# Second half's FFN down projections: rounded weight tile against rounded and residual input in one 512-column product

## Chip, cores and metric
One core of one Trainium2 chip. The metric is the device time of one execution in microseconds. The kernel before takes 2387.88 us (median of three runs, 2387.2 to 2388.28).

## What is computed
The reference runs two blocks of two layers each over 256 tokens of width 1024. Only the FFNs of the second block are touched:

```python
def swiglu_2(x, w_in, w_out):
    gate, up = jnp.split(x @ w_in, 2, axis=-1)
    return (jax.nn.silu(gate) * up) @ w_out
...
    for i in range(DEPTH):
        h = x + 0.5 * swiglu_2(rms_norm_2(x, norm_ffn1[i]), w_ffn1_in[i], w_ffn1_out[i])
        ...
        h = h + 0.5 * swiglu_2(rms_norm_2(h, norm_ffn2[i]), w_ffn2_in[i], w_ffn2_out[i])
```

w_in is 1024 x 5632, so there are four such FFNs in the second half of the kernel, each with 22 weight blocks of 1024 x 256 for `x @ w_in` (the kernel's helper calls that side "down").

## The kernel before, in words
**Number format.** A product in float32 is made from float32r parts. A weight block arrives by DMA in `raw` (1 MB, ring of RAW = 4), ScalarE rounds it to `whi` (split_hi, L458), and VectorE subtracts to get the residual `wlo` (split_lo, L1021). The input is held as `u_hi` and `u_lo` likewise. Each product is then three: whi·u_hi, whi·u_lo, wlo·u_hi (mm3, L1824); TensorE reloads its 128x128 weight tile for each.

**A block on TensorE.** a_block waits until wlo of the block is there (lo_ready) and until the PSUM bank has been emptied (bank_evac, two banks in turn, both in `ab`), and then issues 2 output tiles x 8 input tiles x 3 = 48 products of 256 columns, and raises blk_done. ffn_a does a first_block (it follows the input as it comes, tile by tile; behind it stand the squares, L2072, which sum the RMS norm), one static block, and a loop of five times four blocks. Call the 22 blocks 0 to 21.

**ScalarE and VectorE** go through the same blocks in pairs (a gate block and an up block), in a loop of five times two pairs and one static pair, each in a fixed order. ScalarE in ffn2_pair: round the weight block that is two ahead (AHEAD = 2), wait for the scaled gate, Silu (L642), round the next block, wait for the product, round it to h_hi (L646). VectorE: wait for the gate block, multiply it by rstd out of PSUM into `gated` (L1077; this empties the bank), split_lo of two ahead, wait for the up block and for POOL, multiply (L1082; this empties the other bank), split_lo, h_lo (L1086). POOL multiplies Silu's result by rstd (L432). ScalarE needs a table for Silu, and each round of its loop holds two table loads: one ahead of the first activation of the round (in this loop that is L458, the rounding) and one ahead of Silu.

The first half's ffn_pair is built differently: there ScalarE begins a pair by waiting for the finished block (done), and rounds two ahead after that:

```python
                done(n + 2 * k, it)
                split_hi(n + 2 * k + AHEAD, it)
                nc.scalar.activation(gated, v2(ab[:, b, :]), ACT.Silu).then_inc(bank_evac[b], 1)
```

SyncE reloads a slot of `raw` when the block in it is done (L380). After block 21, 11 "up" blocks (w_out) follow with 48 products of 256 columns each; their splits run freely, two ahead. The norm ahead of the FFN (norm2) ends with a Sqrt on ScalarE (L635), which waits for the squares, and a reciprocal on VectorE.

Of the kernel before, what the change touches and what calls it, by code (L numbers as in the profile page):

```python
# [19 lines left out]
F32R = mybir.dt.float32r  # L20
I32 = mybir.dt.int32
ALU = mybir.AluOpType
ACT = mybir.ActivationFunctionType
# [3 lines left out]
P = 128  # L27
T = 256
D = 1024
DM = D // P  # L30
# [6 lines left out]
RAW = 4  # L37
# [54 lines left out]
def build(nc, xT, xn, lnrows, gaterows, stream, start, mods, params, wbd, wa2, pT, pos, masks, onehot, rb, toep, outT):  # L92
    with ExitStack() as ctx:
        def sb(name, shape, dt=F32):
            return ctx.enter_context(nc.sbuf_tensor(name, shape, dt))
# [4 lines left out]
        def sem(name):  # L100
            return ctx.enter_context(nc.semaphore(name))
# [3 lines left out]
        wlo = nc.alloc_sbuf_tensor_at("wlo", [P, RAW, BLK], F32R, offset=RING_AT)  # L105
        whi = sb("whi", [P, RAW, BLK], F32R)
        x = sb("x", [P, DM, T])
        u_hi = sb("u_hi", [P, DM, T], F32R)
        u_lo = sb("u_lo", [P, DM, T], F32R)
        h_hi = sb("h_hi", [P, 2 * PAIRS, T], F32R)  # L110
        h_lo = sb("h_lo", [P, 2 * PAIRS, T], F32R)
        sc = sb("sc", [P, 44, T])
        gated = sc[:, 40:42, :]
        prod = sc[:, 42:44, :]
        modmem = sb("modmem", [P, MODRING, D])
# [12 lines left out]
        rstd = sb("rstd", [P, 2, T])  # L128
# [9 lines left out]
        def col(name, i=0, n=1):  # L138
            return par[:, AT[name][0] + i:AT[name][0] + i + n]

        ident = col("ident", 0, 128)
        meanones = mean_r[:].bitcast(F32)
# [9 lines left out]
        acc = ps("acc", [P, 4, 512])  # L152
        ab = ps("ab", [P, 2, 512])
        mb = ps("mb", [P, 2, 512])
        acc8 = acc[:].rearrange("p b (m t) -> p (b m) t", m=2)

        def v2(bank):
            return bank.rearrange("p (m t) -> p m t", m=2)
# [88 lines left out]
        x_ready = sem("x_ready")  # L247
        rinv_ready = sem("rinv_ready")
        silu_ready = sem("silu_ready")
        g2_ready = sem("g2_ready")  # L250
        rcol_ps = sem("rcol_ps")
        rcol_ready = sem("rcol_ready")
        scaled = sem("scaled")
        csig_ready = sem("csig_ready")
        act_chain = sem("act_chain")
        dve_chain = sem("dve_chain")
        pool_chain = sem("pool_chain")
        small_in = sem("small_in")
        wbd_in = sem("wbd_in")

# [96 lines left out]
        def at(n, it, per=RAW):  # L357

            return n if it is None else it * per + n
# [81 lines left out]
        def _(act):  # L441
# [11 lines left out]
            def split_hi(n, it=None):  # L453

                if n >= NBLK:
                    return
                act.wait_ge(raw_ready[n % RAW], at(16 * (n // RAW + 1), it, 16))
                nc.scalar.activation(whi[:, n % RAW, :], raw[:, n % RAW, :], ACT.Copy).then_inc(hi_ready, 1)  # L458
# [149 lines left out]
            def norm2(l, which):  # L608

                gc = AT["norms2"][0] + 16 * which + 8 * l  # L610

                def lead(q):
                    act.wait_ge(x_ready, cnt["x"] + q + 1)
                    for m in (2 * q, 2 * q + 1):
                        ins = nc.scalar.activation(u_hi[:, m, :], x[:, m, :], ACT.Copy, scale=par[:, gc + m:gc + m + 1])
                    ins.then_inc(uhi_ready, 1)

                def square(q):
                    nc.scalar.activation(sc[:, Z + 2 * q:Z + 2 * q + 2, :], x[:, 2 * q:2 * q + 2, :],
                                         ACT.Square).then_inc(sq_ready, 1)  # L620

                lead(0)
                if (l, which) != (0, 0):
                    catch_up()
                lead(1)
                square(0)
                square(1)
                lead(2)
                square(2)
                lead(3)  # L630
                square(3)
                cnt["x"] += 4
                cnt["var"] += 1
                act.wait_ge(var_ready, cnt["var"])
                nc.scalar.activation(rstd[:, 0, :], mb[:, 1, 0:T], ACT.Sqrt, bias=col("eps6")).then_inc(std_ready, 1)  # L635

            def ffn2_pair(n, k, j, it):

                b = (a[0] + 2 * k) % 2
                split_hi(n + 2 * k + AHEAD, it)  # L640
                act.wait_ge(bank_evac[b], at((a[0] + 2 * k) // 2 + 1, it, 2))
                nc.scalar.activation(gated, gated, ACT.Silu).then_inc(silu_ready, 1)  # L642
                split_hi(n + 2 * k + 1 + AHEAD, it)
                act.wait_ge(bank_evac[1 - b], at((a[0] + 2 * k + 1) // 2 + 1, it, 2))
                o = bass.ds(at(2 * j, it, 4), 2)
                nc.scalar.activation(h_hi[:, o, :], prod, ACT.Copy).then_inc(hhi_ready, 1)  # L646

# [356 lines left out]
        def _(dve):  # L1004
# [19 lines left out]
            def done(n, it=None):  # L1024
                dve.wait_ge(blk_done, at(n - START + 1, it))
# [46 lines left out]

            def ffn2_pair(n, k, j, it):

                b = (a[0] + 2 * k) % 2
                done(n + 2 * k, it)
                nc.vector.tensor_tensor(gated, v2(ab[:, b, :]), rstd[:, 0, :].unsqueeze(1).broadcast_to([P, 2, T]),  # L1077
                                        ALU.mult).then_inc(bank_evac[b], 1)
                split_lo(n + 2 * k + AHEAD, it)
                done(n + 2 * k + 1, it)  # L1080
                dve.wait_ge(g2_ready, at(cnt["g2"] + k + 1, it, 2))
                nc.vector.tensor_tensor(prod, gated, v2(ab[:, 1 - b, :]), ALU.mult).then_inc(bank_evac[1 - b], 1)  # L1082
                split_lo(n + 2 * k + 1 + AHEAD, it)
                dve.wait_ge(hhi_ready, at(cnt["hhi"] + k + 1, it, 2))
                o = bass.ds(at(2 * j, it, 4), 2)
                nc.vector.tensor_tensor(h_lo[:, o, :], prod, h_hi[:, o, :].bitcast(F32), ALU.subtract)\  # L1086
                    .then_inc(h_ready, 1)

                dve.wait_ge(h_ready, at(cnt["hhi"] + k + 1, it, 2))
# [722 lines left out]
        def _(pe):  # L1812
# [15 lines left out]
            def split_ready(n, it=None):  # L1828
                pe.wait_ge(lo_ready, at(n + 1, it))

            def a_block(n, an, it=None, ms=(0, 1)):
# [9 lines left out]
                                  u_hi[:, k, :], u_lo[:, k, :], k == 0, k == DM - 1)  # L1841
                ins.then_inc(blk_done, 1)

            def own_block(bank):

                n = g[0]
                split_ready(n)
                wh = whi[:, n % RAW, :].rearrange("p (k c) -> p k c", k=DM)
                wl = wlo[:, n % RAW, :].rearrange("p (k c) -> p k c", k=DM)
                for m in range(2):  # L1850
                    for k in range(DM):
                        ins = mm3(bank[:, m * T:m * T + T], wh[:, k, m * P:m * P + P], wl[:, k, m * P:m * P + P],
                                  u_hi[:, k, :], u_lo[:, k, :], k == 0, k == DM - 1)
                ins.then_inc(blk_done, 1)
                g[0] += 1
# [152 lines left out]
            def ffn_a(behind=None):  # L2008
                first_block()
                if behind is not None:  # L2010
                    behind()
                a_static(1)
                with pe.Fori(0, 5) as it:
                    for j in range(RAW):
                        a_block(g[0] + j, a[0] + j, it)
                g[0] += 20
                a[0] += 20
# [10 lines left out]
                pe.wait_ge(h_ready, cnt["h"])  # L2028
                d_last(FFN_B - 2)

            def ffn2(behind):
                ffn_a(behind)

                pe.wait_ge(h_ready, cnt["h"] + 1)
                b_block(g[0], h_hi, h_lo, 0, None, True)
                with pe.Fori(0, 2) as it:
                    for j in range(RAW):
                        pe.wait_ge(h_ready, at(cnt["h"] + 2 + j, it))
                        b_block(g[0] + 1 + j, h_hi, h_lo, 2 + 2 * j, it)
                g[0] += 9  # L2040
                cnt["h"] += FFN_B
                pe.wait_ge(h_ready, cnt["h"])
                b_last(g[0], h_hi, h_lo, 18)
                g[0] += 2
# [19 lines left out]
                pe.wait_ge(n0_ready, 2 * n + 2)  # L2064
                turn(1, range(4, 8))

            def squares():

                cnt["sq"] += 1
                pe.wait_ge(sqsum_ready, cnt["sq"])  # L2070
                for m in range(2):
                    ins = nc.tensor.matmul(mb[:, 1, 0:T], meanones, sc[:, Z + m, :], start=(m == 0), stop=(m == 1))  # L2072
                ins.then_inc(var_ready, 1)

            def spread_bias():
# [215 lines left out]

            def window(l):
                first_block()
                squares()
                a_static(2)

                pe.wait_ge(rinv_ready, 4 * l + 2)
# [49 lines left out]

            def extra(l):
                first_block()
                squares()  # L2350
                a_static(3)
                pe.wait_ge(plo_ready, l + 1)
                b_static(h_hi, h_lo, 1)
# [18 lines left out]
                ffn(2 * l + 1, spread_bias if l == 1 else None)  # L2372
                norm1(3 * l + 2)
            for l in range(DEPTH):
                ffn2(squares)
                window(l)
                ffn2(squares)
                extra(l)


# [160 lines left out]
```

## Time and profile before

| | |
|---|---|
| median of three runs | 2387.88 us |
| the profiled execution, its own time | 2389.0 us |
| its span, first to last instruction | 2386.9 us |
| mean granted TensorE clock | 0.984 of 2.4 GHz |
| TensorE busy | 2273.7 us, 95% |
| VectorE, ScalarE, GpSimd busy | 1664.8, 1190.5, 230.3 us |
| DMA | 471.53 MB, 198 GB/s |

Matmul records overlap, because one is still draining while the next has begun: the time that a product takes of a stream is the distance between two starts, not the length of one. A releaser in brackets is what ended the idle time before an instruction.

### The profile page before, as it was taken

To read this page: it belongs to the slowest core of one execution; us is meant where nothing else is said; L and a number is where in the kernel's file an instruction comes from. 1 tells how busy PE (TensorE), PEld (TensorE's weight loads), DVE (VectorE), ACT (ScalarE), POOL (GpSimd) and SP (SyncE) were. 2 spreads that over 40 slices of the span, in tenths; PEclk is the share of its full clock that TensorE was granted. 3 is DMA by queue.
4 is the path that set the end of the run, shared out by engine and by line. 5 is a ranking of instruction groups with operands and counts; after the bars stand their busy time and mean duration, and the time that the engine had idled before them with its cause. 6 is when DMAs were issued, how large, how long until landed. Compare 5 with 4: busy or idle time off the path is not lost.

```text
span 2386.9 us, 40650 instructions
## 1 busy us (share of the span) xinstructions
PE 2273.7 (95%) x16788; PEld 2152.9 (90%) x16788; DVE 1664.8 (70%) x1725; ACT 1190.5 (50%) x1213; POOL 230.3 (10%) x199
## 2 busy tenths in 40 slices
PE   4999889999999989999999999999999999999999
PEld 4997888799889877899799997999999999799999
DVE  5997786786689976855655569865565546996555
ACT  2443555455455445455355455665355435465534
POOL 0122000010111300000022000012001200001200
PEclk9999999999999999999999999999999999999999
DMA  8996433586569752555545543444545454244453
GB/s 346 352 354 227 164 131 124 204 326 252 196 244 362 283 203 78 197 192 177 185 177 191 177 159 106 159 177 176 187 171 172 181 179 162 102 159 177 176 186 136
DMA packets 75936, 471.53 MB, mean 198 GB/s; under 512 B 8707, under 2 KB 8963, under 8 KB 27580
## 3 DMA queue, kind: packets, MB, share of 16 engines
q1 hardware_dynamic: 53136, 383.80, 44.1%
q0 software_dynamic: 18976, 68.71, 7.8%
q10 hardware_dynamic: 3724, 17.56, 1.9%
q8 instruction: 78, 1.28, 0.2%
q14 instruction: 22, 0.18, 0.0%
HBM read 468.97 MB, written 1.06 MB: 197 GB/s over the span
## 4 chain that ended last, share of the span: by engine, by line
PE 77%; DVE 12%; ACT 6%; DMA 4%; issue 2%; ACTq 0%; DVEq 0%; SPq 0%
PE ab L1824 49%; PE acc L1824 13%; PE acc L1946 9%; DVE wlo L1021 3%; ACT whi L458 2%; DMA raw<-stream 2%; PE mb L2183 1%; DMA par<-params 1%; DVE sc L1635 1%; DMA modmem<-mods 1%; DVE sc L1106 1%; PE acc L2211 1%; PE mb L1824 0%; DVE rstd L1225 0%; DVE x L1222 0%
## 5 line engine op out<-in xcount | busy, mean ns | idle before, releaser
L1824 PE MATMUL ab<-u_hi,whi 128*128 128x256 f32 x3664 | 1053.2, 287 | 26.6 <-DVE u_lo L1203 11.7
L1824 PE MATMUL ab<-u_lo,whi 128*128 128x256 f32 x3664 | 1044.3, 285 | 0.0
L1824 PE MATMUL ab<-u_hi,wlo 128*128 128x256 f32 x3664 | 1043.7, 285 | 0.0
L1021 DVE TENSOR_TENSOR wlo<-raw,whi 128x2048 fp32r<-128x2048 f32 x361 | 826.8, 2292 | 297.3 <-ACT whi L458 295.7
L458 ACT ACTIVATE whi<-raw 128x2048 fp32r<-128x2048 f32 x361 | 688.9, 1910 | 474.1 <-DMA raw<-stream 302.8
L1824 PEld LDWEIGHTS ab<-u_hi,whi 128*128 128x128 f32 x3664 | 710.7, 194 | 42.6 <-issue 28.6
L1824 PEld LDWEIGHTS ab<-u_lo,whi 128*128 128x128 f32 x3664 | 711.2, 194 | 0.3
L1824 PEld LDWEIGHTS ab<-u_hi,wlo 128*128 128x128 f32 x3664 | 710.9, 194 | 0.0
L1824 PE MATMUL acc<-h_hi,whi 128*128 128x256 f32 (+1 forms) x1032 | 293.4, 284 | 4.2 <-ACT sc L835 1.6
L1824 PE MATMUL acc<-h_lo,whi 128*128 128x256 f32 (+1 forms) x1032 | 292.0, 283 | 0.0
L1824 PE MATMUL acc<-h_hi,wlo 128*128 128x256 f32 (+1 forms) x1032 | 292.0, 283 | 0.0
L432 POOL TENSOR_TENSOR sc<-sc,rstd 128x512 f32<-128x512 f32 x44 | 110.1, 2502 | 987.5 <-ACT sc L642 987.5
L1824 PEld LDWEIGHTS acc<-h_hi,whi 128*128 128x128 f32 x1032 | 198.0, 192 | 5.9 <-DVE h_lo L1719 1.9
L1824 PEld LDWEIGHTS acc<-h_lo,whi 128*128 128x128 f32 x1032 | 198.1, 192 | 0.1
L1824 PEld LDWEIGHTS acc<-h_hi,wlo 128*128 128x128 f32 x1032 | 198.0, 192 | 0.0
L1106 DVE SCALAR_TENSOR_TENSOR sc<-modmem,cact,sc 128x1024 f32 (+1 forms) x112 | 152.3, 1360 | 7.6 <-DVE h_lo L1068 2.7
L1946 PE MATMUL acc<-whi,h_hi 128*128 128x512 f32 x448 | 148.6, 396 | 0.8 <-DVE wlo L1021 0.7
L1946 PE MATMUL acc<-wlo,h_hi 128*128 128x512 f32 x448 | 147.7, 394 | 0.0
L1946 PE MATMUL acc<-whi,h_lo 128*128 128x512 f32 x448 | 147.2, 393 | 0.0
L413 POOL DMA_DIRECT2D modmem<-mods x128 | 68.2, 534 | 812.2 <-DVE sc L1103 578.5
L1082 DVE TENSOR_TENSOR sc<-sc,ab 128x512 f32<-128x512 f32 x44 | 30.3, 688 | 121.7 <-PE ab L1824 118.2
L1946 PEld LDWEIGHTS acc<-whi,h_hi 128*128 128x128 f32 x448 | 85.3, 192 | 19.3 <-issue 1.7
(330 smaller groups left out, 2062.7 us busy)
## 6 DMA issues: line engine op xcount, KB each, us to landing
raw<-stream SPq DMA_DIRECT2D x365, 1024.0 KB, 4.8
modmem<-mods POOLq DMA_DIRECT2D x128, 512.0 KB, 6.1
sc<-lnrows ACTq DMA_DIRECT2D x5, 1024.0 KB, 4.8
sc<-start ACTq DMA_DIRECT2D x4, 1024.0 KB, 16.4
gateb<-gaterows ACTq DMA_DIRECT2D x6, 512.0 KB, 3.8
hank<-toep POOLq DMA_DIRECT2D x8, 192.0 KB, 3.8
x<-xT ACTq DMA_DIRECT2D x1, 1024.0 KB, 31.2
x<-xn ACTq DMA_DIRECT2D x1, 1024.0 KB, 4.8
```

The lines of the kernel that those rows point to most:

```text
L413: pool.dma_start(modmem[:, i % MODRING, :], mods[i]).then_inc(mod_in[i % MODRING], 16)
L432: nc.gpsimd.tensor_tensor(gated, gated, r, ALU.mult).then_inc(g2_ready, 1)
L458: nc.scalar.activation(whi[:, n % RAW, :], raw[:, n % RAW, :], ACT.Copy).then_inc(hi_ready, 1)
L1021: nc.vector.tensor_tensor(wlo[:, n % RAW, :], raw[:, n % RAW, :], whi[:, n % RAW, :].bitcast(F32), ALU.subtract).then_inc(lo_ready, 1)
L1082: nc.vector.tensor_tensor(prod, gated, v2(ab[:, 1 - b, :]), ALU.mult).then_inc(bank_evac[1 - b], 1)
L1106: nc.vector.scalar_tensor_tensor(out=out, in0=part, scalar=cact[:, k:k + 1], in1=out, op0=ALU.mult, op1=ALU.add).then_inc(mod_done, 1)
L1635: ins = nc.vector.scalar_tensor_tensor(out=sc[:, 28 + c, :], in0=cpad[:, c, t:t + T], scalar=w, in1=sc[:, 28 + c, :], op0=ALU.mult, op1=AL ...
L1824: ins = nc.tensor.matmul(out, l, r, start=first and i == 0, stop=last and i == 2, skip_group_check=True)
L1946: ins = nc.tensor.matmul(acc[:, 2 * t + c, :], l, w[:, k, 512 * c:512 * c + 512], start=first and k == 0 and w is wh and l is hh, stop=las ...
L2183: ins = nc.tensor.matmul(mb[:, k % 2, o:o + w], l, r, start=(c == 0), stop=(c == len(terms) - 1), skip_group_check=True)
L2211: ins = nc.tensor.matmul(out, v(h, kt), turned(k)[:, kt * T:kt * T + T], start=(kt == 0), stop=(kt == 1))
```

## The change
In the four FFNs of the second half, each block on TensorE is 16 pairs of products instead of 16 triples: whi against a 512-column operand made of u_hi and u_lo (256 columns each), written to 512 columns of a PSUM bank, and wlo against u_hi (256 columns), added to the first 256. A block now takes two whole banks (`ab` for even blocks, `mb` for odd ones), one for each output tile. Its halves must be added when the result is taken: ScalarE waits for the block and copies the second half to SBUF, VectorE adds the first half to it, and the multiplications by rstd and by the gate follow, now from SBUF. ScalarE's rounding of the block two ahead stands behind that wait and that copy. The squares behind the first block go to a bank of `acc`, since `mb` is in use.

```diff
-        u_hi = sb("u_hi", [P, DM, T], F32R)
-        u_lo = sb("u_lo", [P, DM, T], F32R)
+        uu = sb("uu", [P, 2, DM, T], F32R)
+        u_hi, u_lo = uu[:, 0], uu[:, 1]
...
+        spare_lo = sc[:, 12:16, :].rearrange("p (a m) t -> p a m t", a=2)
...
+        def wide(an):
+
+            return ab if an % 2 == 0 else mb
+
+        def part_hi(an):
+
+            return wide(an)[:, :, 0:T]
+
+        def part_lo(an):
+
+            return wide(an)[:, :, T:2 * T]
...
@@ ScalarE, norm2 and ffn2_pair
-                nc.scalar.activation(rstd[:, 0, :], mb[:, 1, 0:T], ACT.Sqrt, bias=col("eps6")).then_inc(std_ready, 1)
+                var = mb[:, 1, 0:T] if which % 2 else acc[:, 3, 0:T]
+                nc.scalar.activation(rstd[:, 0, :], var, ACT.Sqrt, bias=col("eps6")).then_inc(std_ready, 1)
...
-                b = (a[0] + 2 * k) % 2
+                b = a[0] + 2 * k
+                done(n + 2 * k, it)
+                nc.scalar.activation(spare_lo[:, 0], part_lo(b), ACT.Copy).then_inc(ylo_ready, 1)
                 split_hi(n + 2 * k + AHEAD, it)
-                act.wait_ge(bank_evac[b], at((a[0] + 2 * k) // 2 + 1, it, 2))
+                act.wait_ge(bank_evac[b % 2], at(b // 2 + 1, it, 2))
                 nc.scalar.activation(gated, gated, ACT.Silu).then_inc(silu_ready, 1)
+                done(n + 2 * k + 1, it)
+                nc.scalar.activation(spare_lo[:, 1], part_lo(b + 1), ACT.Copy).then_inc(ylo_ready, 1)
                 split_hi(n + 2 * k + 1 + AHEAD, it)
...
@@ VectorE, ffn2_pair
-                b = (a[0] + 2 * k) % 2
-                done(n + 2 * k, it)
-                nc.vector.tensor_tensor(gated, v2(ab[:, b, :]), rstd[:, 0, :].unsqueeze(1).broadcast_to([P, 2, T]),
-                                        ALU.mult).then_inc(bank_evac[b], 1)
+                b = a[0] + 2 * k
+                dve.wait_ge(ylo_ready, at(2 * cnt["g2"] + 2 * k + 1, it, 4))
+                nc.vector.tensor_tensor(gated, part_hi(b), spare_lo[:, 0], ALU.add).then_inc(sum_made, 1)
+                dve.wait_ge(sum_made, at(2 * cnt["g2"] + 2 * k + 1, it, 4))
+                nc.vector.tensor_tensor(gated, gated, rstd[:, 0, :].unsqueeze(1).broadcast_to([P, 2, T]),
+                                        ALU.mult).then_inc(bank_evac[b % 2], 1)
                 split_lo(n + 2 * k + AHEAD, it)
-                done(n + 2 * k + 1, it)
+                dve.wait_ge(ylo_ready, at(2 * cnt["g2"] + 2 * k + 2, it, 4))
+                nc.vector.tensor_tensor(spare_lo[:, 1], part_hi(b + 1), spare_lo[:, 1], ALU.add)\
+                    .then_inc(sum_made, 1)
+                dve.wait_ge(sum_made, at(2 * cnt["g2"] + 2 * k + 2, it, 4))
                 dve.wait_ge(g2_ready, at(cnt["g2"] + k + 1, it, 2))
-                nc.vector.tensor_tensor(prod, gated, v2(ab[:, 1 - b, :]), ALU.mult).then_inc(bank_evac[1 - b], 1)
+                nc.vector.tensor_tensor(prod, gated, spare_lo[:, 1], ALU.mult)\
+                    .then_inc(bank_evac[(b + 1) % 2], 1)
...
@@ TensorE
+            def wide_block(n, an, it=None, first=False):
+
+                split_ready(n, it)
+                pe.wait_ge(bank_evac[an % 2], at(an // 2, it, 2))
...
+                bank = wide(an)
+                for k, m in ([(k, m) for k in range(DM) for m in range(2)] if first else
+                             [(k, m) for m in range(2) for k in range(DM)]):
+                    if first and (k % 2, m) == (0, 0):
+                        pe.wait_ge(u_ready, cnt["u"] + k // 2 + 1)
+                    nc.tensor.matmul(bank[:, m, :].rearrange("p (a t) -> p a t", a=2), wh[:, k, m * P:m * P + P], uu[:, :, k, :],
+                                     start=k == 0, stop=k == DM - 1, skip_group_check=True)
+                    ins = nc.tensor.matmul(bank[:, m, 0:T], wl[:, k, m * P:m * P + P], u_hi[:, k, :],
+                                           start=False, stop=k == DM - 1, skip_group_check=True)
+                ins.then_inc(blk_done, 1)
...
-            def ffn2(behind):
-                ffn_a(behind)
+            def ffn2():
+                wide_block(g[0], a[0], None, True)
+                cnt["u"] += 4
+                squares(acc[:, 3, 0:T])
+                wide_block(g[0] + 1, a[0] + 1)
+                g[0] += 2
+                a[0] += 2
+                with pe.Fori(0, 5) as it:
+                    for j in range(RAW):
+                        wide_block(g[0] + j, a[0] + j, it)
+                g[0] += 20
+                a[0] += 20
```

## Rows read from the trace of the kernel before

**Rows 1.** The page: busy time by engine, and shares of the chain that ended last.
```profile
PE 2273.7 (95%) x16788; PEld 2152.9 (90%) x16788; DVE 1664.8 (70%) x1725; ACT 1190.5 (50%) x1213; POOL 230.3 (10%) x199
...
PE 77%; DVE 12%; ACT 6%; DMA 4%; issue 2%; ACTq 0%; DVEq 0%; SPq 0%
```

**Rows 2.** Chain that ended last, first FFN of the second half: start, length, what.
```profile
1194.56 1.93 ACT whi L458
...
1196.51 2.30 DVE wlo L1021
...
1198.94 113.17 PE ab L1824 x941
```

**Rows 3.** Costliest groups: TensorE's products of down blocks (count; busy, mean ns).
```profile
L1824 PE MATMUL ab<-u_hi,whi 128*128 128x256 f32 x3664 | 1053.2, 287 | 26.6 <-DVE u_lo L1203 11.7
```

**Rows 4.** Timeline, TensorE, second half: first products of block 3 and block 4 (start, length).
```profile
1204.79 0.28 PE L1824 MATMUL ab<-u_hi,whi 128*128 128x256 f32 x1
...
1210.55 0.28 PE L1824 MATMUL ab<-u_hi,whi 128*128 128x256 f32 x1
```

**Rows 5.** Timeline, TensorE, first half's up blocks with 512 columns (products merged in pairs).
```profile
1129.26 0.62 PE L1946 MATMUL acc<-whi,h_hi 128*128 128x512 f32 x2
...
1130.62 0.39 PE L1946 MATMUL acc<-whi,h_hi 128*128 128x512 f32 x1
```

**Rows 6.** Timeline, ScalarE, second half: one loop round's head, and the next one's.
```profile
1212.31 1.28 ACT L458 ACT_TABLE_LOAD   x1
...
1215.53 1.28 ACT L642 ACT_TABLE_LOAD   x1
...
1235.35 1.28 ACT L458 ACT_TABLE_LOAD   x1
```

**Rows 7.** Timeline, VectorE, second half, beside blocks 3 and 4.
```profile
1205.06 0.69 DVE L1077 TENSOR_TENSOR sc<-ab,rstd 128x512 f32<-128x512 f32 x1 [1.58 <-PE ab L1824]
1205.66 2.28 DVE L1021 TENSOR_TENSOR wlo<-raw,whi 128x2048 fp32r<-128x2048 f32 x1
1210.84 0.69 DVE L1082 TENSOR_TENSOR sc<-sc,ab 128x512 f32<-128x512 f32 x1 [2.89 <-PE ab L1824]
```

**Rows 8.** Timeline, ScalarE, first half: a loop round's first pair.
```profile
1085.91 1.28 ACT L458 ACT_TABLE_LOAD   x1 [4.28 <-PE ab L1824]
1087.21 1.91 ACT L458 ACTIVATE whi<-raw 128x2048 fp32r<-128x2048 f32 x1
...
1090.43 0.60 ACT L489 ACTIVATE sc<-ab 128x512 f32<-128x512 f32 x1
1090.92 1.91 ACT L458 ACTIVATE whi<-raw 128x2048 fp32r<-128x2048 f32 x1
```

**Rows 9.** Timeline, VectorE, the same pair.
```profile
1089.15 2.29 DVE L1021 TENSOR_TENSOR wlo<-raw,whi 128x2048 fp32r<-128x2048 f32 x1 [5.49 <-ACT whi L458]
```

**Rows 10.** Timeline, TensorE, the block behind it: its first two products, and the last before.
```profile
1091.28 0.28 PE L1824 MATMUL ab<-u_hi,wlo 128*128 128x256 f32 x1
1091.57 0.38 PE L1824 MATMUL ab<-u_hi,whi 128*128 128x256 f32 x1
1091.79 0.28 PE L1824 MATMUL ab<-u_lo,whi 128*128 128x256 f32 x1
```

**Rows 11.** Timeline, POOL, second half: the multiplication by rstd, two of 44.
```profile
1198.51 1.44 POOL L432 TENSOR_TENSOR sc<-sc,rstd 128x512 f32<-128x512 f32 x1 [8.23 <-ACT sc L642]
1206.49 2.60 POOL L432 TENSOR_TENSOR sc<-sc,rstd 128x512 f32<-128x512 f32 x1 [6.54 <-ACT sc L642]
```

**Rows 12.** DMA issues of the page: KB each, us to landing.
```profile
raw<-stream SPq DMA_DIRECT2D x365, 1024.0 KB, 4.8
```

**Rows 13.** Timeline, ScalarE, first FFN of the second half, behind the Sqrt.
```profile
1193.27 1.28 ACT L458 ACT_TABLE_LOAD   x1
```

**Rows 14.** Timeline, TensorE, third FFN of the second half: squares, and a product of block 1.
```profile
1791.80 1.13 PE L2072 MATMUL mb<-sc,mean_r 128*128 128x256 f32 x4 [2.16 <-DVE sc L1305]
...
1795.47 0.41 PE L1824 MATMUL ab<-u_lo,whi 128*128 128x256 f32 x1
```

More of the change, by code:

```diff
@@ L249, in build @@
         silu_ready = sem("silu_ready")
+        ylo_ready = sem("ylo_ready")
+        sum_made = sem("sum_made")
         g2_ready = sem("g2_ready")
@@ L252, in build @@
         rcol_ready = sem("rcol_ready")
-        scaled = sem("scaled")
         csig_ready = sem("csig_ready")
@@ L256, in build @@
         dve_chain = sem("dve_chain")
-        pool_chain = sem("pool_chain")
         small_in = sem("small_in")
@@ L634, in norm2 @@
                 act.wait_ge(var_ready, cnt["var"])
-                nc.scalar.activation(rstd[:, 0, :], mb[:, 1, 0:T], ACT.Sqrt, bias=col("eps6")).then_inc(std_ready, 1)
+                var = mb[:, 1, 0:T] if which % 2 else acc[:, 3, 0:T]
+                nc.scalar.activation(rstd[:, 0, :], var, ACT.Sqrt, bias=col("eps6")).then_inc(std_ready, 1)
             def ffn2_pair(n, k, j, it):
-                b = (a[0] + 2 * k) % 2
+                b = a[0] + 2 * k
+                done(n + 2 * k, it)
+                nc.scalar.activation(spare_lo[:, 0], part_lo(b), ACT.Copy).then_inc(ylo_ready, 1)
                 split_hi(n + 2 * k + AHEAD, it)
-                act.wait_ge(bank_evac[b], at((a[0] + 2 * k) // 2 + 1, it, 2))
+                act.wait_ge(bank_evac[b % 2], at(b // 2 + 1, it, 2))
                 nc.scalar.activation(gated, gated, ACT.Silu).then_inc(silu_ready, 1)
+                done(n + 2 * k + 1, it)
+                nc.scalar.activation(spare_lo[:, 1], part_lo(b + 1), ACT.Copy).then_inc(ylo_ready, 1)
                 split_hi(n + 2 * k + 1 + AHEAD, it)
-                act.wait_ge(bank_evac[1 - b], at((a[0] + 2 * k + 1) // 2 + 1, it, 2))
+                act.wait_ge(bank_evac[(b + 1) % 2], at((b + 1) // 2 + 1, it, 2))
                 o = bass.ds(at(2 * j, it, 4), 2)
@@ L1842, in a_block @@
                 ins.then_inc(blk_done, 1)
+            def wide_block(n, an, it=None, first=False):
+                split_ready(n, it)
+                pe.wait_ge(bank_evac[an % 2], at(an // 2, it, 2))
+                wh = whi[:, n % RAW, :].rearrange("p (k c) -> p k c", k=DM)
+                wl = wlo[:, n % RAW, :].rearrange("p (k c) -> p k c", k=DM)
+                bank = wide(an)
[8 more added lines that the diff above has]
+                ins.then_inc(blk_done, 1)
             def own_block(bank):
@@ L2065, in norm1, with squares @@
                 turn(1, range(4, 8))
-            def squares():
+            def squares(out):
                 cnt["sq"] += 1
@@ L2071, in squares @@
                 for m in range(2):
-                    ins = nc.tensor.matmul(mb[:, 1, 0:T], meanones, sc[:, Z + m, :], start=(m == 0), stop=(m == 1))
+                    ins = nc.tensor.matmul(out, meanones, sc[:, Z + m, :], start=(m == 0), stop=(m == 1))
                 ins.then_inc(var_ready, 1)
@@ L2293, in window @@
                 first_block()
-                squares()
+                squares(mb[:, 1, 0:T])
                 a_static(2)
@@ L2349, in extra @@
                 first_block()
-                squares()
+                squares(mb[:, 1, 0:T])
                 a_static(3)
@@ L2374, in _ @@
             for l in range(DEPTH):
-                ffn2(squares)
+                ffn2()
                 window(l)
-                ffn2(squares)
+                ffn2()
                 extra(l)
```

## The prediction
> **What bounds the kernel now.** The page first [rows 1]: TensorE is busy 95% of the span and carries 77% of the chain that ended last, VectorE 12%, ScalarE 6%. So TensorE's time is what a change must save. The chain of waits through the first touched FFN says it more sharply [rows 2]: from 1198.94 to the end of the FFN's down part it is TensorE alone, 113.17 us; only ahead of it do one rounding (1.93 us) and one subtraction (2.30) stand in it. Hence in these stages a shorter block is worth its full length, as long as ScalarE and VectorE deliver the split weights in time; whether they still do decides this case.
>
> A product of 256 columns has records of some 287 ns [rows 3], but these overlap. Between the first product of block 3 and that of block 4 lie 1210.55 - 1204.79 = 5.76 us for 48 products, so **120 ns each**, without a pause [rows 4]. A round of four blocks takes 1235.35 - 1212.31 = 23.04 us = 4 x 5.76 [rows 6]: nothing in the loop stalls.
>
> **TensorE's part.** Removed per tile pair: three products of 256 columns. Added: one of 512 and one of 256. The trace has 512-column products, each with its own weight load, in the first half: from 1129.26 to 1130.62 six of them start, 1.36 / 6 = **226.7 ns** each [rows 5]. The pair should take 226.7 + 120 = 346.7 ns instead of 360, since only one fixed cost of some 13 ns goes; the columns stay 768. A block then takes 16 x 346.7 = **5.547 us**, 0.213 less. No row shows a stream that alternates the two widths. Bounds: above, 3 x 120 = 360 ns (no gain); below, 1.5 x 226.7 = 340 (cost by column at the wide rate). I take the sum of the two rows, the nearest. Of 88 blocks, blocks 0 and 1 of each FFN hide behind the norm (below); the other 80 give -17.0 us.
>
> The Trainium skill, TensorE: Matmul & The Clock Gate, section Back-to-back issue gap, gives an isolated gap of N / 2.4 + 2.5 ns; an estimate by it is 16 x (215.8 + 109.2) = 5.20 us for a block after and 5.24 before, a gain of 0.04. The trace's 5.76 for the block before speaks against its small fixed part.
>
> **The new wait on ScalarE.** Before, ScalarE rounded the block two ahead whenever it had arrived. Now `done` of block n stands first, then the copy of the second half, then the rounding of n + 2, VectorE's subtraction, and TensorE needs the result when block n + 1 ends, one block later. The first half already has such an order, and gives the links:
> - end of a block to the waiting engine: block 3 starts at 1204.79, VectorE at 1205.06 [rows 4, 7]: 0.27;
> - the copy out of PSUM, to the start of the next activation: as Silu's 1090.43 to 1090.92 [rows 8], 0.49, taken as 0.48;
> - rounding 1.91, and start of the subtraction: 1087.21 to 1089.15 [rows 8, 9]: 1.94;
> - subtraction 2.29, and from its end at 1091.44 to TensorE at 1091.57 [rows 9, 10]: 0.13.
>
> Sum 0.27 + 0.48 + 1.94 + 2.29 + 0.13 = 5.11 us. Block time is 5.55, so an ordinary block keeps 0.44 of cover. VectorE's two new operations (add, then multiply out of SBUF, 0.69 each as L1077 [rows 7]) end 0.27 + 0.60 + 0.05 + 0.69 + 0.05 + 0.69 = 2.35 after the block, and whi is there at 2.69, so they cost nothing while that 0.34 lasts; behind it they delay the subtraction.
>
> **The table load.** Each loop round of ScalarE has two table loads of 1.28 us [rows 6]. The first stands ahead of the round's first activation. Today that is a rounding with slack behind it: free. After the change it is the copy, and it stands *behind* the wait. The first half shows just that: 1085.91, a load that began when TensorE was done, then 1.30 to the rounding [rows 8]. So in the first pair of a round the chain is 5.11 + 1.30 = **6.41 us**, against 5.55: TensorE stalls 0.86 before block 2 of the round. A restart loses another 0.10: after 1091.57 the next product starts 0.22 later instead of 0.12 [rows 10]. Check: the first half's chain without the copy is 6.41 - 0.48 = 5.93, 0.17 over 5.76, and TensorE there starts at 1091.57 instead of 1091.28 + 0.12 = 1091.40: 0.17. So 0.96 us for each of rounds 2 to 5, 4 x 4 = 16 times: **+15.4 us**. A round becomes 6.51 + 3 x 5.547 = 23.15 us instead of 23.04.
>
> The rest of that round holds: Silu's own table load (1.28) ends Silu at about 5.9 after the block, POOL adds 1.44 to 2.60 [rows 11], at most 8.5; the product ends at 9.3 and the subtraction for block 3 of the round at 11.5, and TensorE wants it at 6.51 + 5.55 = 12.06. That is 0.4 of cover over the worst POOL row.
>
> **The first round.** Behind the Sqrt comes a table load at 1193.27 [rows 13], then the rounding, the subtraction and TensorE at 1198.94 [rows 2]: this chain already ends last. The copy lengthens it by 0.48. The squares that start it are held by VectorE's sum in two FFNs (as at 1791.80 [rows 14]) and come some 0.05 earlier in the others. In three FFNs block 2 so starts 0.48, 0.43 and 0.43 later; in the third FFN TensorE ran at the lower of its two clocks in block 1 (0.41 us a record instead of 0.28 [rows 14]) and is itself last there: -0.14. Sum **+1.2 us**.
>
> **Costed at nothing:** 88 copies on ScalarE (half busy) and 88 more operations on VectorE outside the chains above; SyncE's reloads, issued at blk_done as before, land in 4.8 us [rows 12] and are wanted two blocks later less a rounding, over 11 us; without that cover a late load would add to each stall. SyncE and POOL pass no new step. Block 20's pair has no table load, so the up blocks behind it start on time.
>
> The Trainium skill, ScalarE: Activation LUTs, section What ACT_TABLE_LOAD costs, adds about 1.38 us of drain to each switch. The rows show 1.30 from the load's start to the next activation; an estimate by the page would add those 1.38 us to each of the 19 chains, about +26 us.
>
> **Sum:** -17.0 + 15.4 + 1.2 = -0.4 us. The profiled execution would go from 2389.0 (its span 2386.9) to 2388.6; that execution stands 1.1 above the median of 2387.88, so I give 2387.5. About 0.2%, 4.8 us, is what a measurement of this kernel can tell from no change.
>
> The balance is fine. All in all the change is 64 x block time - 356.6 + 1.2 us (per FFN four blocks in the first round and three in each of four further rounds follow the block time; the rest follows the chain), and 16 to 19 us for each us of chain. So 5 ns more per pair of products (351.7) give +4.7 us, 0.3 us more of chain +5.
>
> **Rivals.**
> - *The table load is not in the chain* (it is placed ahead of the wait, or the round needs one only at Silu). Then no round stalls: -17.0 + 1.2 = -15.8, **2372**. For: 0.44 of cover. Against: rows 8, same form of code, load behind the wait. 0.08.
> - *The wide product gains nothing* (slower): if a weight load in a stream of uneven widths keeps TensorE at 360 ns a pair, blocks stay 5.76, each table-load round stalls 6.41 - 5.76 + 0.10 = 0.75, 16 x 0.75 = 12, and the first rounds add 1.4: +13.4, **2401**. It decides from about 352 ns a pair. Against: the fixed 13 ns is the same in both rows [rows 4, 5], each with its own weight load. 0.08.
> - *The copy costs twice* (slower), because its input lies in two banks as two pieces of 256: 0.96 instead of 0.48, 19 chains x 0.48 = +9.1, ordinary chains at 5.59 just over the block time: some 2 more. **2398**. Silu's 512 lay in one bank [rows 8]. 0.06.
> - *A table load holds ScalarE for 2.7 us* where it stands behind a wait: the round's chain is 7.8, 19 chains get 1.38 more, +26: **2413**. It would have shown as a gap behind a load; it does not [rows 8]. 0.03.
>
> That the change does not do what it says can hardly be: the products are written out one by one.
>
> **Chances.** The forecast has 0.75; of that 0.66 lie within 0.2%, 0.04 below and 0.05 above. So faster 0.12, within 0.2% 0.66, slower 0.22. The range holds the forecast's own spread (pair of products within 341 to 352 ns, chain within 0.3 us) and reaches up toward the copy's case: 2381 to 2396.
>
> **What the profile after would show.** A group of 128x512 products on `ab` and on `mb`, 704 each, records near 0.39 us, starts 346.7 ns apart per pair; TensorE waiting for wlo 16 times more, for 0.8 to 0.9 us by the starts; in each round a table load behind a wait for TensorE, then the copy, then L458's rounding; a round of 23.15 us; no wait of TensorE for the copy, the adds or POOL elsewhere. It is wrong if a round has no stall, if pairs are 352 ns or more apart, if the copy takes over 0.6 us, or if TensorE stalls in every block.

## The result and the profile after

The changed kernel takes 2377.65 us (median of five, 2372.52 to 2381.47) against 2388.28 for the kernel before in the same comparison: ratio 0.9951, 95% interval 0.9938 to 0.9963. It is **faster by 10.6 us, 0.5%**, where no change and a range of 2381 to 2396 were forecast. One of the five executions of the kernel before took 2752.62 us and is left out of the ratio; without it that median is 2388.08. Run again beside the kernel before on another occasion (e0 below) the ratio was 0.9946 (0.9932 to 0.9959).

The profiled execution is the slowest of the five, 2381.47 us, span 2379.7. The page, its head, the chain by line and the new groups (to hold against [rows 1, 3]):

```profile
PE 2258.0 (95%) x15380; PEld 2072.6 (87%) x15380; DVE 1733.5 (73%) x1813; ACT 1232.8 (52%) x1301; POOL 219.3 (9%) x199
...
PE 77%; DVE 12%; ACT 6%; DMA 3%; issue 2%; ACTq 0%; SPq 0%; DVEq 0%
...
L1879 PE MATMUL ab<-uu,whi 128*128 128x512 f32 x704 | 252.0, 400 | 8.7 <-DVE uu L1323 4.9
L1879 PE MATMUL mb<-uu,whi 128*128 128x512 f32 x704 | 249.9, 398 | 0.0
L1881 PE MATMUL ab<-uu,wlo 128*128 128x256 f32 x704 | 198.4, 282 | 0.0
```

1408 products fewer on TensorE, 88 operations more on each of VectorE and ScalarE, shares of the chain as before, but for DMA (3% instead of 4%). The groups are those forecast. What was forecast and is *not* there are 16 stalls for wlo. The listing of waits (us in total, times, longest) has four on these blocks, one in each FFN's first round, where the kernel before waits too in three of the four:

```profile
PE ab L1879 <- DVE wlo L1039: 3.8, 4, 1.1
```

The timeline of ScalarE at the head of a round, first FFN, and the head of the next round:

```profile
1215.90 0.62 ACT L664 ACTIVATE h_hi<-sc 128x512 f32 x1
1216.54 1.28 ACT L655 ACT_TABLE_LOAD   x1
1219.15 0.60 ACT L655 ACTIVATE sc<-ab 128x512 f32<-128x512 f32 x1 [1.33 <-PE ab L1881]
1219.64 1.91 ACT L471 ACTIVATE whi<-raw 128x2048 fp32r<-128x2048 f32 x1
...
1238.72 1.28 ACT L655 ACT_TABLE_LOAD   x1
```

The load runs straight behind h_hi, and the wait for TensorE (1.33 us) comes *after* it: it is free. In the first half's form [rows 8] the load came after the wait. A round takes 1238.72 - 1216.54 = 22.18 us, four blocks of 5.546, with no stall. VectorE's part is hidden as forecast:

```profile
1219.78 0.69 DVE L1095 TENSOR_TENSOR sc<-ab,sc 128x512 f32<-128x512 f32 x1 [0.85 <-ACT sc L655]
1220.50 0.69 DVE L1097 TENSOR_TENSOR sc<-sc,rstd 128x512 f32<-128x512 f32 x1
1221.58 2.29 DVE L1039 TENSOR_TENSOR wlo<-raw,whi 128x2048 fp32r<-128x2048 f32 x1 [0.39 <-ACT whi L471]
```

In the third FFN, with the same order and no stall either, a round takes longer, 1835.27 - 1812.66 = 22.61 us:

```profile
1812.66 1.28 ACT L655 ACT_TABLE_LOAD   x1
...
1835.27 1.28 ACT L655 ACT_TABLE_LOAD   x1
```

A pair of products takes 22.18 / 64 = 346.6 ns in the first two FFNs and 22.61 / 64 = **353.3 ns** in the last two; call these the short and the long pair. The stretches of the loops of the first and third FFN (us, then busy time and instructions of PE, PEld, DVE, ACT, POOL; granted clock; DMA share; GB/s) show the same granted clock of 1.00 (2.4 GHz), the same traffic and TensorE busy throughout:

```profile
1202.20:1307.70 105.50, 105.50 (x609) 93.16 (x610) 75.87 (x67) 65.72 (x64) 21.25 (x10) 1.00 0.53 189
...
1798.10:1905.60 107.50, 107.49 (x608) 93.26 (x609) 75.89 (x67) 65.77 (x65) 21.21 (x10) 1.00 0.51 185
```

To see where the time came from, take from the timelines the start of the Sqrt behind each FFN's first block and that of the next norm. This holds 20 wide blocks, the up blocks and a norm, in us:

| from Sqrt to Sqrt | FFN 1 | FFN 2 | FFN 3 | FFN 4 |
|---|---|---|---|---|
| before | 191.63 | 191.63 | 192.43 | 191.63 |
| after | 189.01 | 187.85 | 190.00 | 189.99 |
| difference | -2.62 | -3.78 | -2.43 | -1.64 |

The rows for FFN 2, before and after (ScalarE's timeline):

```profile
1565.38 0.48 ACT L635 ACTIVATE rstd<-mb,par 128x256 f32<-128x256 f32 x1 [2.13 <-PE mb L2072]
1757.01 0.48 ACT L635 ACTIVATE rstd<-mb,par 128x256 f32<-128x256 f32 x1 [2.32 <-PE mb L2072]
```

```profile
1566.71 0.47 ACT L649 ACTIVATE rstd<-acc,par 128x256 f32<-128x256 f32 x1 [2.30 <-PE acc L2123]
1754.56 0.47 ACT L649 ACTIVATE rstd<-mb,par 128x256 f32<-128x256 f32 x1 [2.41 <-PE mb L2123]
```

The four differences sum to -10.5 us, close to the difference of the medians; with other draws of the short and the long pair (below) this sum would be another. The span shrank by 7.2 only, since this execution reached the first of these Sqrts 2.8 us later (1195.56 against 1192.78), after 1.2 thousand us that the change does not touch. The eleven traces of this case, in all of which this part is the same, reach it after 1187.9 to 1201.3 us. In this part TensorE's granted clock falls to 0.50 (1.2 GHz) some times for 3.4 to 10.2 us: 34 us in all in e4 and e8, which come at 1189.6 and 1187.9, and 68 us in e5, which comes at 1201.3. So these falls go with much of the spread of 5 to 10 us that executions of *either* kernel show, but not with all: before had 58 us of them and after 55, and after came later. No run tests it.

### The profile page after: what moved, and what is told of

The parts are those of the page before. It is cut to its first block, busy times and chain, and to the rows that moved or that the text cites. A ratio compares the mean times of both kernels' runs of the same rounds, so it can differ in the third digit from the quotient of the medians.

```text
span 2379.7 us, 38110 instructions
## 1 busy us (share of the span) xinstructions
PE 2258.0 (95%) x15380; PEld 2072.6 (87%) x15380; DVE 1733.5 (73%) x1813; ACT 1232.8 (52%) x1301; POOL 219.3 (9%) x199
## 4 chain that ended last, share of the span: by engine, by line
PE 77%; DVE 12%; ACT 6%; DMA 3%; issue 2%; ACTq 0%; SPq 0%; DVEq 0%
PE ab L1848 30%; PE acc L1848 13%; PE acc L1987 9%; PE ab L1879 7%; PE mb L1879 6%; DVE wlo L1039 3%; PE ab L1881 3%; PE mb L1881 3%; ACT whi L471 2%; DMA raw<-stream 2%; PE mb L2234 1%; DMA par<-params 1%; DVE sc L1659 1%; PE acc L2262 1%; DVE sc L1130 1%
## 5 line engine op out<-in xcount | busy, mean ns | idle before, releaser
L1848 PE MATMUL ab<-uu,whi 128*128 128x256 f32 x4512 | 830.4, 287 | 25.2 <-DVE uu L1227 11.7
L1848 PEld LDWEIGHTS ab<-uu,whi 128*128 128x128 f32 x4512 | 711.6, 194 | 40.1 <-issue 22.8
L1848 PE MATMUL ab<-uu,wlo 128*128 128x256 f32 x2256 | 643.2, 285 | 0.0
L1848 PEld LDWEIGHTS ab<-uu,wlo 128*128 128x128 f32 x2256 | 437.7, 194 | 0.0
L1879 PE MATMUL ab<-uu,whi 128*128 128x512 f32 x704 | 252.0, 400 | 8.7 <-DVE uu L1323 4.9
L1879 PE MATMUL mb<-uu,whi 128*128 128x512 f32 x704 | 249.9, 398 | 0.0
L1881 PE MATMUL ab<-uu,wlo 128*128 128x256 f32 x704 | 198.4, 282 | 0.0
L1881 PE MATMUL mb<-uu,wlo 128*128 128x256 f32 x704 | 197.4, 280 | 0.0
L445 POOL TENSOR_TENSOR sc<-sc,rstd 128x512 f32<-128x512 f32 x44 | 98.2, 2231 | 991.4 <-ACT sc L658 991.4
L1879 PEld LDWEIGHTS ab<-uu,whi 128*128 128x128 f32 x704 | 133.6, 190 | 42.6 <-issue 9.5
L1879 PEld LDWEIGHTS mb<-uu,whi 128*128 128x128 f32 x704 | 132.6, 188 | 31.4
```

Source lines behind the costliest of these rows:

```text
L445: nc.gpsimd.tensor_tensor(gated, gated, r, ALU.mult).then_inc(g2_ready, 1)
L1848: ins = nc.tensor.matmul(out, l, r, start=first and i == 0, stop=last and i == 2, skip_group_check=True)
L1879: nc.tensor.matmul(bank[:, m, :].rearrange("p (a t) -> p a t", a=2), wh[:, k, m * P:m * P + P], uu[:, :, k, :], start=k == 0, stop=k == DM ...
L1881: ins = nc.tensor.matmul(bank[:, m, 0:T], wl[:, k, m * P:m * P + P], u_hi[:, k, :], start=False, stop=k == DM - 1, skip_group_check=True)
```

## The experiments

Each kernel is the changed one with the edit shown. Kernels e0 to e3 shared a chip and runs of the kernel before (median 2387.34), as did e4 to e7 (2387.92); e8 had 2389.75.

**e0: no edit**, to see whether the two times of a pair belong to a place in the program.

> The changed kernel unchanged. Theory: with the granted clock at 1.00 a pair of products takes either 346.7 or 353.3 ns, and which of the two holds for a whole FFN and is drawn anew only where the clock of TensorE has fallen and risen; so FFNs of this execution show one value each, 20 blocks x 16 x 6.7 ns = 2.1 us apart per FFN, and the times of several executions spread over some 8.5 us, from about 2372 to 2381. Rival: the value belongs to the place of the FFN in the program (third and fourth 353.3, first and second 346.7), then it is the same here.

2375.39 us (2372.69 to 2378.26). Pairs: 353.3, 353.3, 346.7 and 353.3 ns in FFN 1 to 4, where the profile above had 346.7, 346.7, 353.3 and 353.3. The rival fell: the value is not tied to the place. It holds through an FFN's loop. That only a change of the clock draws it anew falls with e1.

**e1: a second wait ahead of the copy.**

```diff
                 done(n + 2 * k, it)
+                r = n + 2 * k + AHEAD
+                act.wait_ge(raw_ready[r % RAW], at(16 * (r // RAW + 1), it, 16))
                 nc.scalar.activation(spare_lo[:, 0], part_lo(b), ACT.Copy).then_inc(ylo_ready, 1)
```

> A second wait, for the weight block two ahead, stands between the wait for the finished block and the copy, in every pair. Theory: the table load runs behind a wait that is an instruction of its own, and ahead of a wait that the activation itself carries; with two waits the first becomes an instruction, the load falls behind it, the chain is 6.41 us, TensorE stalls 0.86 to 0.96 us in each round from the second on, a round is 23.15 us instead of 22.19, and the kernel is 15 us slower than the changed one: about 2393. Rival: the load is issued early whatever stands ahead of it, or 1.3 us in this chain is hidden: no change, about 2378.

2394.97 us (2391.99 to 2397.17), ratio to before 1.003 (1.0018 to 1.0042): 19.6 over e0. The instructions of the three kernels on ScalarE say why (ISA is an instruction that does nothing but wait; blk_done tells of a finished block, raw_ready of a weight block that has arrived):

```
before, first half           changed                      e1
L457 ISA [waits blk_done]    L655 ACT_TABLE_LOAD          L656 ISA [waits blk_done]
L458 ACT_TABLE_LOAD          L655 ACTIVATE                L657 ACT_TABLE_LOAD
L458 ACTIVATE                     [waits blk_done]        L657 ACTIVATE
     [waits raw_ready0]                                        [waits raw_ready1]
```

A wait that stands directly ahead of an activation is carried by it, and the load, placed ahead of the activation, is free of that wait. Only the first of two waits becomes an instruction of its own, with the load behind. The timelines of e1, ScalarE, VectorE and TensorE:

```profile
1216.28 1.28 ACT L657 ACT_TABLE_LOAD   x1 [2.81 <-PE ab L1883]
1217.57 0.60 ACT L657 ACTIVATE sc<-ab 128x512 f32<-128x512 f32 x1
1218.07 1.90 ACT L471 ACTIVATE whi<-raw 128x2048 fp32r<-128x2048 f32 x1
```

```profile
1220.00 2.29 DVE L1041 TENSOR_TENSOR wlo<-raw,whi 128x2048 fp32r<-128x2048 f32 x1 [0.38 <-ACT whi L471]
```

```profile
1216.01 0.40 PE L1881 MATMUL mb<-uu,whi 128*128 128x512 f32 x1
...
1222.43 0.49 PE L1881 MATMUL ab<-uu,whi 128*128 128x512 f32 x1 [0.61 <-DVE wlo L1041]
```

That block's predecessor began at 1216.01, so from block to block it is 6.42 us, where the prediction's chain had 6.41. Rounds take 23.17 us with the short pair and 23.48 with the long (forecast: 23.15). The four Sqrt-to-Sqrt times sum to 773.3 us against 759.5 in e0: 13.8 of the 19.6; the rest of the medians' difference is not attributed. Moreover **each restart draws the pair's time anew**, with the clock at 1.00: behind the 16 stalls and the four first rounds of this profile the pair took 346.7 ns seven times and 353.3 thirteen times.

**e2: TensorE's products as before, the take as changed.**

```diff
-                    nc.tensor.matmul(bank[:, m, :].rearrange("p (a t) -> p a t", a=2), wh[:, k, m * P:m * P + P], uu[:, :, k, :],
-                                     start=k == 0, stop=k == DM - 1, skip_group_check=True)
+                    nc.tensor.matmul(bank[:, m, 0:T], wh[:, k, m * P:m * P + P], u_hi[:, k, :],
+                                     start=k == 0, stop=False, skip_group_check=True)
+                    nc.tensor.matmul(bank[:, m, T:2 * T], wh[:, k, m * P:m * P + P], u_lo[:, k, :],
+                                     start=False, stop=k == DM - 1, skip_group_check=True)
```

> The take of the result as changed (copy, add, multiplications, two banks a block), but TensorE's products as before: 48 of 256 columns, 120 ns each. Theory: the take costs nothing in the loops and about 0.4 to 0.5 us at the first round of three or four FFNs, blocks are 5.76 us: 1 to 2 us over the kernel before, about 2390, and the executions spread as little as those of before (some 1 us). Rival: the take has a cost in the loops that the shorter block hid: rounds over 23.04 us and a time over 2393.

2389.09 us (2385.32 to 2393.03), ratio 1.0002 (0.9992 to 1.0012). Sqrt to Sqrt is 192.12 us in all four FFNs, 0.49 over 191.63: one copy in the first round, nothing in the loops. (FFN 3 of the kernel before had 192.43: there the lower clock fell into block 1 [rows 14], which it did not in e2.) The small spread that was expected did not come; the kernel before spread over 10 us in this comparison as well.

**e8: the new products alone, the take as before.** ScalarE's waits and copies and VectorE's adds are out, and the bank's first half is taken, so that the product of the rounded weights with the residual input is formed but left out of the result:

```diff
-                done(n + 2 * k, it)
-                nc.scalar.activation(spare_lo[:, 0], part_lo(b), ACT.Copy).then_inc(ylo_ready, 1)
...
-                dve.wait_ge(ylo_ready, at(2 * cnt["g2"] + 2 * k + 1, it, 4))
-                nc.vector.tensor_tensor(gated, part_hi(b), spare_lo[:, 0], ALU.add).then_inc(sum_made, 1)
-                dve.wait_ge(sum_made, at(2 * cnt["g2"] + 2 * k + 1, it, 4))
-                nc.vector.tensor_tensor(gated, gated, rstd[:, 0, :].unsqueeze(1).broadcast_to([P, 2, T]),
+                done(n + 2 * k, it)
+                nc.vector.tensor_tensor(gated, part_hi(b), rstd[:, 0, :].unsqueeze(1).broadcast_to([P, 2, T]),
```

> The new products alone: 512 and 256 columns into two banks, but the take, the waits and the order of ScalarE and VectorE of the kernel before, from the first half of each bank. It leaves out the product of the rounded weights with the residual input, which is formed and not added. Theory: this has all that the change gains (20 blocks x 16 x 13.3 or 6.7 ns, 4.3 or 2.1 us per FFN) without the 0.49 us at the first rounds, so from one Sqrt to the next an FFN with its norm takes 187.4 or 189.5 us instead of 191.6, and the kernel is some 2 us faster than the changed one: about 2374. Rival: the take costs more than e2 showed once blocks are shorter, then this is 2370 or less.

2373.59 us (2372.01 to 2373.87), as the theory had it. Sqrt to Sqrt: 187.37 us with the short pair (FFN 2), 189.55 and 189.52 with the long one (FFN 3 and 4), each 0.45 to 0.48 below the changed kernel's 187.85, 190.00 and 189.99. With e2 this splits the change: **the products give 4.3 us or 2.1 us per FFN by the draw, the take costs 0.49 once per FFN.** Two short and two long FFNs give -12.7, the take +2.0, the clock in FFN 3 of before -0.8, and a late weight block in FFN 1 (below) +1.2: -10.3 us, against the -10.5 of the table.

**e6: each copy twice**, to measure the cover.

```diff
+                nc.scalar.activation(sc[:, 8:10, :], part_lo(b), ACT.Copy)
                 nc.scalar.activation(spare_lo[:, 0], part_lo(b), ACT.Copy).then_inc(ylo_ready, 1)
```

> Each copy is made twice (the first to a place that nobody reads): 0.49 us more between the finished block and the rounding. Theory: the chain from a block's end to the next subtracted block is 0.20 + 0.49 + 1.94 + 2.29 + 0.13 = 5.05 us in the changed kernel's trace, with the second copy 5.54, just inside a block of 5.547 or 5.653: stalls of nothing to 0.1 us a block, and 0.49 us at each first round: 2377 to 2383. Rival: another wait is in that chain already (the adds on VectorE), then TensorE stalls by 0.3 us or more in each of 80 blocks: over 2400.

2382.23 us (2379.76 to 2389.18). Blocks are 5.55 to 5.75 us, now and then stalling by a hair and drawing a new pair time; first rounds 0.49 longer. Behind the first round no block stalls by 0.3 us, so the rival fell. The cover is the half microsecond computed: one copy fits into it, two fill it.

**e3 and e5: the same products in runs.** e3 issues two of 512 columns, then their two of 256; e5 eight and eight.

```diff
+                    for k, m in tiles[i:i + 2]:
+                        nc.tensor.matmul(bank[:, m, :].rearrange("p (a t) -> p a t", a=2), wh[:, k, m * P:m * P + P],
+                                         uu[:, :, k, :], start=k == 0, stop=k == DM - 1, skip_group_check=True)
+                    for k, m in tiles[i:i + 2]:
+                        ins = nc.tensor.matmul(bank[:, m, 0:T], wl[:, k, m * P:m * P + P], u_hi[:, k, :],
+                                               start=False, stop=k == DM - 1, skip_group_check=True)
```

> The same products in another order: two of 512 columns, then the two of 256 that belong to them. Theory: the 6.7 ns come with the step between the widths; with half as many steps a pair takes 346.7 or about 350 ns, the spread of the executions halves to about 4 us and the median falls by some 2 us. Rival: they belong to the 512-column product: again 346.7 and 353.3, no change in time.

> Eight products of 512 columns, then the eight of 256, in each output tile (in an FFN's first block two and two). Runs of two gave 348.3 ns a pair in every FFN, one step down and up for four products, 3.3 ns over 2 x 346.7. Theory: the extra is paid once for each step between the widths, so with runs of eight it is 3.3 ns for 16 products and a pair takes 347.1 ns, a block 5.553 us, 1.6 us less than with runs of two over 80 blocks, and no spread from it. Rival: it is paid by each product or by place: 348.3 again, or two values again.

e3: 2374.05 us (2371.64 to 2378.61); a block takes 5.573 us in every FFN, 348.3 ns a pair: one value, between the two. Its ratio, 0.9942 (0.9928 to 0.9956), cannot be told from e0's. e5: 2376.57 us (2368.61 to 2382.58), a block 5.586 us, 349.1 ns a pair, again one value, but *more* than with runs of two. So the extra is not one fixed sum for each step between widths; that theory fell. In runs of eight a wide product takes 0.230 us on average (1.84 / 8), over the 226.7 ns of [rows 5]:

```profile
1230.35 2.00 PE L1883 MATMUL ab<-uu,whi 128*128 128x512 f32 x8
1232.19 1.12 PE L1886 MATMUL ab<-uu,wlo 128*128 128x256 f32 x8
1233.14 2.00 PE L1883 MATMUL ab<-uu,whi 128*128 128x512 f32 x8
```

The single starts in this trace say where it sits. From start to start, the mean of 23 such runs in the first FFN, the eight wide products take 233, 236, 228, 233, 231, 227, 227 and 227 ns, the eight narrow ones 113, 119 and then 120 ns. The extra lies in the first five wide products behind narrow ones. In the pairs of the changed kernel it is the wide product too that differs: 230 + 117 ns in the short pair, 236 + 117 in the long one.

**e4 and e7: splits ahead of the wait and the adds** on both engines; e7 has e5's runs too.

```diff
+                split_hi(n + 2 * k + AHEAD, it)
                 done(n + 2 * k, it)
                 nc.scalar.activation(spare_lo[:, 0], part_lo(b), ACT.Copy).then_inc(ylo_ready, 1)
-                split_hi(n + 2 * k + AHEAD, it)
...
+                split_lo(n + 2 * k + AHEAD, it)
                 dve.wait_ge(ylo_ready, at(2 * cnt["g2"] + 2 * k + 1, it, 4))
                 nc.vector.tensor_tensor(gated, part_hi(b), spare_lo[:, 0], ALU.add).then_inc(sum_made, 1)
```

> ScalarE rounds the block two ahead before it waits for the finished block and copies, and VectorE subtracts before it adds: the splits run freely as in the kernel before. Theory: the loops had no stall, so nothing changes there; in the first round the copy (0.49 us) leaves the chain behind the Sqrt, which gains 0.4 to 0.5 us in each of four FFNs, 2 us in all: about 2373 to 2374. Rival: ScalarE's wait costs the changed kernel something in the loops as well (the two pair times come from it), then the pair takes 346.7 ns throughout and the gain is 4 us or more.

> e4 and e5 together. Theory: the gains add: some 2 us by the first rounds, 2 to 4 us by the pair's time: about 2371, below both kernels. Rival: the free order of the splits makes its own waits (POOL and the product come later behind the rounding), then it is no better than e5.

2452.77 us, ratio 1.0267 (1.0252 to 1.0281), and 2450.71: both theories fell. They are some 65 us over the kernel before and 75 over the changed one, where 2 (e4) and 4 to 6 us (e7) under the changed one were expected. The timelines of ScalarE and of VectorE in e4; ScalarE's runs from one round's first rounding to the next round's:

```profile
1217.73 1.91 ACT L471 ACTIVATE whi<-raw 128x2048 fp32r<-128x2048 f32 x1
...
1223.86 1.90 ACT L471 ACTIVATE whi<-raw 128x2048 fp32r<-128x2048 f32 x1
...
1229.65 0.63 ACT L664 ACTIVATE h_hi<-sc 128x512 f32 x1 [3.40 <-DVE sc L1106]
1230.19 1.90 ACT L471 ACTIVATE whi<-raw 128x2048 fp32r<-128x2048 f32 x1
...
1235.77 0.63 ACT L658 ACTIVATE sc<-sc 128x512 f32<-128x512 f32 x1 [3.20 <-DVE sc L1098]
1236.31 1.90 ACT L471 ACTIVATE whi<-raw 128x2048 fp32r<-128x2048 f32 x1
...
1244.03 1.92 ACT L471 ACTIVATE whi<-raw 128x2048 fp32r<-128x2048 f32 x1
```

```profile
1225.79 2.29 DVE L1039 TENSOR_TENSOR wlo<-raw,whi 128x2048 fp32r<-128x2048 f32 x1 [2.50 <-ACT whi L471]
1228.00 0.68 DVE L1102 TENSOR_TENSOR sc<-mb,sc 128x512 f32<-128x512 f32 x1
1228.82 0.69 DVE L1106 TENSOR_TENSOR sc<-sc 128x512 f32<-128x512 f32 x1
```

The two engines go in lock step. VectorE's add and multiplication wait behind its subtraction, which waits for the rounding, and ScalarE's next operation waits for that multiplication: rounding, subtraction, add, multiplication, Silu or h_hi, all in one row. Two blocks without a table load among them take 1236.31 - 1223.86 = 12.45 us, over the 11.1 that TensorE needs, and a whole round 1244.03 - 1217.73 = 26.30 us, over 22.18. In the changed kernel add and multiplication run *beside* the rounding. No version that computes the whole result is faster than the changed kernel beyond the intervals.

## Why the prediction was wrong, step by step

- **TensorE's part.** 346.7 ns a pair, 5.547 us a block: what the short pair gives. The term of -17.0 us was mis-sized, though, as 353.3 ns is drawn as well: inside the stated bounds of 340 to 360, but past the 352 that the prediction named as a sign of being wrong. With half of the FFNs at the long value it is -12.8 us (40 blocks x 16 x 6.6 ns = 4.2 us given back).
- **The table load.** This step failed: "After the change it is the copy, and it stands *behind* the wait". It stands ahead of it, and the +15.4 us are not there. The durations were right (6.41 us forecast, 6.42 in e1, where the load does stand behind); its place was taken from [rows 8] by likeness of the code, one `done` ahead of an activation. There, the rounding brings a wait of its own, so that `done` becomes an instruction; ahead of the copy `done` is the only wait. The code of both was there to be compared.
- **The ordinary chain.** 5.11 us forecast, 5.05 by the rows after (the copy starts 0.20 us behind the block's end, not 0.27). It held: no stall in the loops, and e6 measured the cover.
- **The first round.** 0.48 us of copy forecast, 0.49 measured by e2 in FFN 1, 2 and 4. In FFN 3 a small gain of 0.14 was forecast for a block 1 at the lower clock, and e2 has 0.31 less than before; but its block 1 ran at the higher clock, so that the sum came near the forecast there by luck.
- **Costed at nothing.** POOL, the adds, the bank waits: no stall from any. POOL's multiplications took 1.44 to 2.89 us, the upper one over the worst row of before, and still inside the cover. The reloads landed in 4.8 us in the median as forecast, but one did not, in FFN 1 (below).
- **The drain.** In e1, where it would count, the copy starts 1.29 us behind the load's start. The Trainium skill, ScalarE: Activation LUTs, section What ACT_TABLE_LOAD costs, has 1.38 us of drain on top of the load; no drain of that length shows here. The Trainium skill, ScalarE: Activation LUTs, section Step-by-step: what each stage is for (Table-load gate), says that the compiler places the load "right before this ACTIVATE"; the traces of all three kernels listed at e1 agree, and what decided here is whether the wait stands ahead of the load or is carried by the ACTIVATE behind it.

The rival that happened is the first, at 0.08: 2372, with no stall in the loops. With the long draw for half of the FFNs it gives -12.8 + 1.2 = -11.6, 2376; measured were 2377.65 and 2375.39. The forecast's own sum was near zero as the difference of two terms of 15 and 17 us, and 0.75 was too much for a case that rested on where one instruction stands.

**A loss that was in no term.** FFN 1 gained 1.2 us less than FFN 2, which has the same short pair (189.01 against 187.85), and with the long pair it takes 191.69 us in e0 and 191.03 in e8, against 190.0 and 189.5 for FFN 4. The traces show where. Ahead of the next norm ScalarE waits for a weight block's DMA, and the rounding of the norm's input stands behind it:

```profile
1371.59 1.92 ACT L471 ACTIVATE whi<-raw 128x2048 fp32r<-128x2048 f32 x1 [1.38 <-DMA raw<-stream]
```

The wait is 1.73 us in e0 and 1.87 in e8. That block needed 6.2, 6.7 and 6.5 us from issue to landing in the three traces, where its like in FFN 4 needed 4.7 to 4.9; during each of the three transfers the queue that the profile calls "instruction" moved a packet of 16 KB. In the kernel before and in e2, whose blocks end later, that packet came 0.1 us after the block had landed (in 4.8 us), and FFN 1 takes as long as FFN 2 and 4. Behind the first of the Sqrts, the eleven traces have 1808 such transfers that run without another weight block beside them: of the 1471 that met no 16 KB instruction packet none took over 5.4 us, of the 337 that met one 53 did. So shorter blocks moved this transfer onto the packet, which slows some of the transfers that it meets. No experiment took the packet away.

What stays open is why the pair has two times.

## What to carry to other kernels

A wait is either carried by the instruction behind it or stands alone, and a table load comes between a lone wait and the activation: so look at the compiled order before pricing a load, and give the first activation of a loop round a single wait. Merging two narrow products into a wide one saves the fixed cost of one product (here 13 ns of 360, or half of that with the long pair), not columns, and is worth it only where the adds it calls for run beside work already there. A split that is moved "ahead, where it is free" can chain two engines that had run side by side. And a block that ends earlier moves every transfer that waits for it: what that transfer then meets is part of the price.

## What the runs showed of the hardware

At a granted clock of 1.00 a stream of 512- and 256-column products in turn runs at 346.7 or at 353.3 ns a pair. The value holds while the stream does not stall, across the 20 blocks behind an FFN's first stall, and is drawn anew at each restart (7 short against 13 long in e1). In runs of two it is 348.3 and in runs of eight 349.1, without a second value; streams of 256 columns alone keep 120 ns. In runs of eight the extra lies in the first five wide products. Why was not found.

A weight block of 1 MB lands 4.8 us behind its issue in the median. Where a 16 KB packet of the instruction queue fell into its transfer, 53 of 337 took over 5.4 us, up to 6.7; where none did, none of 1471.
